# First-tile weight slabs written back as bf16 by SyncE, twelve casting copies moved to the second tile, and earlier seam loads in a hybrid decoder layer

## The diff under test

The internal tensor `wb` grows from 16 to 34 slabs. In the first tile SyncE writes each of the 18 scan slabs from its SBUF buffer to `wb` in bf16 as soon as it has landed, one ahead of the ride before it; a refill of such a buffer now also waits for that write. In tiles 1 to 3 these slabs are read from `wb`. The casting copies from float32 to `wb` are now 12 (`G00` to `G11`), all in the scan of tile 1, one in each of the slots 0 to 11; the first tile reads all its slabs from `wcat`, and `P11a`, `P11b`, `O0` and `O1` are always read from there. The loads that take the buffers of the output slabs are issued before the seventh convolution head of the seam (`n == 6`) instead of after the eighth. The cached keys and values: piece 0 is loaded at the start of the seam and used in it (`n == 5`), piece 1 is loaded at `n == 6` and used in slot 0, slot 1 has none, and the pieces 2 to 7 stand in the slots 2 to 7. Some semaphores are renamed (`pT_out`, `pT_in` to `pT_moved`; `yaT_out`, `ya2_in` to `yaT_moved`); those places are left out here.

```diff
--- before.py
+++ after.py
@@ -215,7 +215,7 @@
     pool_s_d, ssm_s_d, spx_d = dout("pool_s", 112, 1024), dout("ssm_s", 128, 32768), dout("spx", 18 * 128, 512)
 
 
-    wb_d = TT(nc.dram_tensor("wb", [16 * 128, 4096], BF16, kind="Internal"), 4096)
+    wb_d = TT(nc.dram_tensor("wb", [34 * 128, 4096], BF16, kind="Internal"), 4096)
 
     def dkeep(name, cols, dtype, rows=128):
         return TT(nc.dram_tensor(name, [rows, cols], dtype, kind="Internal"), cols)
@@ -371,28 +371,40 @@
                 slab(("O%d" % cb, t), 4 + SLABS.index("O%d" % cb))
     loaded = [0]
 
+    def kept(key):
+
+        return key[0] in SLABS[:18] and key[1] == 0
+
+    def keep_out(key):
+        return at("keep%d_out" % (slab_no[key] % NSLAB), *key)
+
+    def sp_keep(e, name):
+        key = (name, 0)
+        e.wait_ge(*slab_at(key))
+        e.dma(wb_d.a(SLABS.index(name) * 128 * 4096, [1, 4096]), slab_of(key).a(0)).then_inc(*mark("keep%d_out" % (slab_no[key] % NSLAB), *key, by=16))
+
     def load_slabs(e, upto):
 
         while loaded[0] <= min(upto, len(slab_list) - 1):
             n = loaded[0]
             key, index = slab_list[n]
             if n >= NSLAB:
-                e.wait_ge(*filled(*slab_end.get(slab_list[n - NSLAB][0], ())))
+                old = slab_list[n - NSLAB][0]
+                e.wait_ge(*filled(*slab_end.get(old, ())))
+                if kept(old):
+                    e.wait_ge(*keep_out(old))
             src, row = wcat_d, index
-            row_ = SLABS.index(key[0]) - 18 if key[0] != "M" else -1
-            if row_ >= 0 and (key[1] or row_ >= 8):
-                src, row = wb_d, row_
-                e.wait_ge(*at("wb%d_out" % (row % 2), row))
+            if key[0] != "M" and key[1] and SLABS.index(key[0]) < 30:
+                src, row = wb_d, SLABS.index(key[0])
+                e.wait_ge(*(keep_out((key[0], 0)) if kept((key[0], 0)) else at("wb%d_out" % (row % 2), row)))
             e.dma(slabs[n % NSLAB].a(0), src.a(row * 128 * 4096, [1, 4096])).then_inc(*mark("slab%d_in" % (n % NSLAB), *key, by=16))
             loaded[0] = n + 1
 
     def cast_slab(e, row):
 
-        order = list(range(8, 16)) + list(range(8))
-        n = order.index(row)
-        if n >= 2:
-            e.wait_ge(*at("wb%d_out" % (order[n - 2] % 2), order[n - 2]))
-        e.dma(wb_d.a(row * 128 * 4096, [1, 4096]), wcat_d.a((22 + row) * 128 * 4096, [1, 4096])).then_inc(*mark("wb%d_out" % (row % 2), row, by=16))
+        if row >= 20:
+            e.wait_ge(*at("wb%d_out" % (row % 2), row - 2))
+        e.dma(wb_d.a(row * 128 * 4096, [1, 4096]), wcat_d.a((4 + row) * 128 * 4096, [1, 4096])).then_inc(*mark("wb%d_out" % (row % 2), row, by=16))
 
     def next_slab(e, *key):
 
@@ -1294,6 +1306,8 @@
                     pe_sS_yT(e, GROUPS[t - 1][-1])
                 if n == 3 and t == 0:
                     pe_ride(e, "BC0")
+                if n == 5 and 2 <= t:
+                    pe_cache(e, t, -1)
                 if n in (5, 6) and t == 0:
                     pe_norm(e, "mem", n - 5)
             if old and (n < 4 if not new else 2 <= n < 6):
@@ -1334,6 +1348,8 @@
                     act_ride(e, "BC0")
                     for j in range(2):
                         act_norm(e, "mem", j)
+                if n == 5 and 2 <= t:
+                    act_cache(e, t, -1)
                 if n in (6, 7) and t == 0:
                     act_hT(e, "mem", n - 6, mhT, 256)
             if old and (n < 4 if not new else 3 <= n < 7):
@@ -1374,6 +1390,8 @@
                 if n == 3 and t == 0:
                     for j in range(2):
                         dve_mean(e, "mem", j)
+                if n == 5 and 2 <= t:
+                    dve_cache(e, t, -1)
                 if n in (4, 5) and t == 0:
                     dve_norm(e, "mem", n - 4, mnw_bc, at("mnw_in"))
             m = n - 1 if new else n
@@ -1397,11 +1415,18 @@
 
     def pool_seam(e, t):
         new, old = t < 4, t > 0
+        if new and t >= 2:
+            pool_cache(e, t, 0)
         if new and old:
             sample_done(e, t - 1)
         for n in range(8 if new else 6):
             if new:
+                if old and n == 6:
+                    for cb in range(2):
+                        next_slab(e, "O%d" % cb, t - 1)
                 pool_chead(e, t, n)
+                if t >= 2 and n == 6:
+                    pool_cache(e, t, 1)
                 if n == 4 and t == 0:
                     for j in range(2):
                         pool_root(e, "mem", j)
@@ -1410,34 +1435,34 @@
             m = n - 1 if new else n
             if old and 2 <= m < 6:
                 pool_out(e, t - 1, m - 2)
-        if old:
+        if old and not new:
             for cb in range(2):
                 next_slab(e, "O%d" % cb, t - 1)
         if not new:
             return
         next_slab(e, "X0", t)
         next_slab(e, "ZS0", t)
-        if t >= 2:
-            pool_cache(e, t, 0)
         if t == 0:
             pool_mem(e)
         sample_out(e, t - 1)
         pool_hsd(e, t, 0)
         pool_xdd(e, t, 0)
 
+    CACHE_AT = {-1: 0, 0: 1, 2: 2, 3: 3, 4: 4, 5: 5, 6: 6, 7: 7}
+
     def pe_cache(e, t, s):
-        if s < 8 and t == 2:
-            pe_sK(e, s)
-        if s < 8 and t == 3:
-            pe_sV(e, s)
+        if s in CACHE_AT and t == 2:
+            pe_sK(e, CACHE_AT[s])
+        if s in CACHE_AT and t == 3:
+            pe_sV(e, CACHE_AT[s])
 
     def act_cache(e, t, s):
-        if s < 8 and t == 2:
-            act_sK(e, s)
+        if s in CACHE_AT and t == 2:
+            act_sK(e, CACHE_AT[s])
 
     def dve_cache(e, t, s):
-        if s < 8 and t == 3:
-            dve_sV(e, s)
+        if s in CACHE_AT and t == 3:
+            dve_sV(e, CACHE_AT[s])
 
     def pe_slot(e, t, g, j):
         s = g * 4 + j
@@ -1676,14 +1701,12 @@
 
     def pool_slot(e, t, g, j):
         s = g * 4 + j
-        if t >= 2 and 1 <= s < 8:
-            pool_cache(e, t, s)
+        if t >= 2 and s in (1, 3, 4, 5, 6, 7):
+            pool_cache(e, t, max(2, s))
         if j < 3:
             pool_xdd(e, t, s + 1)
-        if t == 0 and s % 2 == 0:
-            cast_slab(e, 8 + s // 2)
-        if t == 1 and s < 12 and s % 3 < 2:
-            cast_slab(e, s // 3 * 2 + s % 3)
+        if t == 1 and s < 12:
+            cast_slab(e, 18 + s)
         if g == 3 and j < 3:
             pool_hsd(e, t, s + 1)
         if j == 0:
@@ -3288,12 +3311,17 @@
         sp_rows(e, 0)
         e.wait_ge(*freed("nt", "s", 0))
         e.dma(shT_d.a(0), hTs.a(0)).then_inc(*mark("shT_out", by=16))
-        sp_ride(e, "BC0")
-        sp_ride(e, "X0")
-        sp_ride(e, "ZS0")
+        for n, name in enumerate(RIDE[:3]):
+            sp_keep(e, name)
+            if n:
+                sp_ride(e, RIDE[n - 1])
+        sp_ride(e, RIDE[2])
         sp_mem(e)
-        for name in RIDE[3:]:
-            sp_ride(e, name)
+        for n, name in enumerate(RIDE[3:]):
+            sp_keep(e, name)
+            if n:
+                sp_ride(e, RIDE[n + 2])
+        sp_ride(e, RIDE[17])
         for t in range(4):
             if t == 1:
                 e.dma(bass.AP(pool_s_d.h, 0, [[7 * 1024, 16], [1024, 7], [1, 1024]]),
```

More of the change, by code:

```diff
@@ L1027, in act_yT @@
         if g and t == 2:
-            e.wait_ge(*(at("pT_out") if g == 3 else filled("ks", 7)))
+            e.wait_ge(*(at("pT_moved", "out") if g == 3 else filled("ks", 7)))
         if g and t == 3:
@@ L1143, in dve_grp @@
                 if g == 3 and t == 3:
-                    e.wait_ge(*at("yaT_out"))
+                    e.wait_ge(*at("yaT_moved", "out"))
             else:
@@ L2569, in sp_pT_out @@
         e.wait_ge(*freed("spT"))
-        e.dma(spt_d.a(0), sm.pT.a(0)).then_inc(*mark("pT_out", by=16))
+        e.dma(spt_d.a(0), sm.pT.a(0)).then_inc(*mark("pT_moved", "out", by=16))
     def sp_sV_first(e):
-        e.wait_ge(*at("pT_out"))
+        e.wait_ge(*at("pT_moved", "out"))
         e.wait_ge(*filled("p", 2, 2, 7))
-        e.dma(sm.pTv.a(0), spt_d.a(0)).then_inc(*mark("pT_in", by=16))
+        e.dma(sm.pTv.a(0), spt_d.a(0)).then_inc(*mark("pT_moved", "in", by=16))
         e.wait_ge(*filled("p", 2, 1, 7))
@@ L2583, in sp_sV_last @@
         e.wait_ge(*freed("vo", 7))
-        e.dma(sya_d.a(0), sm.yaT.a(0)).then_inc(*mark("yaT_out", by=16))
+        e.dma(sya_d.a(0), sm.yaT.a(0)).then_inc(*mark("yaT_moved", "out", by=16))
     def pe_sV(e, m):
@@ L2590, in pe_sV @@
         e.wait_ge(*at("cb_in", 3, m))
-        e.wait_ge(*at("pT_in"))
+        e.wait_ge(*at("pT_moved", "in"))
         for sub in range(2):
@@ L3062, in sp_tail @@
                 e.wait_ge(*filled("o", 3, i8))
-            e.wait_ge(*at("yaT_out"))
-            e.dma(sm.ya2.a(0), sya_d.a(0)).then_inc(*mark("ya2_in", by=16))
+            e.wait_ge(*at("yaT_moved", "out"))
+            e.dma(sm.ya2.a(0), sya_d.a(0)).then_inc(*mark("yaT_moved", "in", by=16))
             e.wait_ge(*filled("yo", 3, 15))
@@ L3091, in pe_tproj @@
         if b == 2:
```

(2 more changed lines are left out.)

## What the kernel has to compute

```python
def _layer(x, hist_pool, hist_conv, h0, mem_k, mem_v, pos0, norm_w, w_in, ...):
    h = _rmsnorm(x, norm_w)
    proj = jnp.einsum('bld,de->ble', h, w_in)                    # 1024 x 12320
    u_pool, z_pool, z_ssd, xbc, dt_raw, q, z_att, gate_logits = jnp.split(proj, _split_points(), axis=-1)
    y_pool = _pool_mixer(pool_ext, pos0, w_pool_grp, pool_scale) * jax.nn.silu(z_pool)
    xbc_c = jax.nn.silu(_causal_dwconv(conv_ext, conv_w, conv_b))
    y_ssm, h_new = _ssd_scan(xs, dt, A, Bm, Cm, h0)              # chunks of 128 tokens
    y_ssd = _rmsnorm(y_ssm * jax.nn.silu(z_ssd), ssd_norm_w)
    y_att = _mem_attention(q, mem_k, mem_v) * jax.nn.silu(z_att)
    merged = (gates[:, :, 0] * (y_pool @ w_pool_out)
              + gates[:, :, 1] * (y_ssd @ w_ssd_out)
              + gates[:, :, 2] * (y_att @ w_att_out))
    return x + merged @ w_out, ...

def reference(...):
    # prompt group: memory keys and values are computed from mem_prompt
    # sample group: 128 sequences of 8 tokens, cached keys and values (256 rows each)
    xp, sp, sc, ss = _layer(xp, hp0, hc0, hs0, mk, mv, 0, *lw)
    xs, sp, sc, ss = _layer(xs, state_pool[l], state_conv[l], state_ssm[l], cache_mem_k[l], cache_mem_v[l], PAST_LEN, *lw)
```

## Where the time went without the edit

| what | value |
|---|---|
| time, median of 3 runs | 1716.04 us (1696.66 to 1731.66) |
| the profiled execution | 1686.24 us, span of its slowest core 1684.7 us |
| PE busy | 1367.4 us, 81% of the span |
| DVE, ACT, POOL busy | 60%, 47%, 34% |
| mean granted TensorE clock, by core | 0.931 to 0.937 |
| software DMA queue (GpSimd's) | 187.51 MB, 55.5% of 16 engines' span |
| hardware DMA queue (SyncE's) | 88.57 MB, 15.9% |
| HBM | 360.76 MB read, 54.43 MB written |
| `s_cb` pieces, issue to landing | median 9.2 us (keys), 8.9 us (values) |
| the sample's products with `s_cb` in tile 2 | first at 922.3 us, last at 1036.7 us, 256 of 166 ns |
| the same in tile 3 | first at 1309.4 us, last at 1423.6 us, 256 of 166 ns |

### One profiled run, no edit

One profiled execution on the slowest core, in us unless ns is written; L12 is line 12 of the kernel. 1 busy time (PEld: TensorE's weight loads), 2 busy tenths in 40 slices (PEclk: granted clock), 3 DMA queues, 4 the chain that ended last, 5 costly groups with the idle time before them and its releaser, 6 DMA issues.

```text
span 1684.7 us, 30018 instructions; the slowest of 8 cores (1669.5 to 1684.7 us)
## 1 busy us (share of the span) xinstructions
PE 1367.4 (81%) x9074; PEld 709.6 (42%) x9074; DVE 1017.2 (60%) x1611; ACT 794.3 (47%) x1570; POOL 567.1 (34%) x775
## 2 busy tenths in 40 slices
PE   3888989888885888776886967889886867899984
PEld 2444555433442444332343434444443434455543
DVE  4566876563775777543385755865467656864433
ACT  3565665342463765322354654652255454653220
POOL 5132344223232344533222432443213333353301
PEclk9999999998997999988997989999999888999997
DMA  9797998965689797667658686427849778238744
GB/s 192 141 174 139 154 159 143 176 209 160 166 172 135 126 138 138 212 215 252 212 133 158 125 159 115 101 87 258 280 153 187 134 132 150 49 107 295 241 163 163
DMA packets 76310, 278.00 MB, mean 165 GB/s; under 512 B 14186, under 2 KB 21482, under 8 KB 56938
## 3 DMA queue, kind: packets, MB, share of 16 engines
q0 software_dynamic: 29056, 187.51, 55.5%
q1 hardware_dynamic: 47098, 88.57, 15.9%
HBM read 360.76 MB, written 54.43 MB: 246 GB/s over the span
## 4 chain that ended last, share of the span: by engine, by line
PE 40%; DMA 23%; DVE 15%; issue 10%; ACT 5%; POOL 4%; SPq 1%; DVEq 1%; ACTq 0%; POOLq 0%
PE psb L106 34%; PE psb L105 5%; DMA slab<-wcat 5%; DMA s_cb<-cv 4%; DMA s_cb<-ck 4%; DVE cacc L134 4%; DMA s_h0n<-sts 3%; DMA ssm_s<-s_h0n 2%; DMA s_xin<-spx 2%; DVE t L124 2%; PE psb L109 2%; DMA xt<-xp 1%; SPq L156 1%; DVE xdt L124 1%; DVE s_cacc L134 1%
## 5 line engine op out<-in xcount | busy, mean ns | idle before, releaser
L106 PE MATMUL psb<-hT,slab 128*128 128x512 bf16 x2560 | 614.6, 392 | 34.0 <-DVE gtmp L134 11.0
L106 PEld LDWEIGHTS psb<-hT,slab 128*128 128x128 bf16 x2560 | 252.0, 101 | 327.6 <-issue 76.3
L134 DVE SCALAR_TENSOR_TENSOR cacc<-cext,cwT,cacc 128x512 f32<-128x512 f32 x288 | 245.1, 857 | 31.2 <-ACT cext L121 10.5
L124 POOL TENSOR_TENSOR xdd<-xdt,ecd 128x512 bf16<-128x512 bf16 x64 | 70.0, 1094 | 320.0 <-DVE xdt L124 266.2
L106 PE MATMUL psb<-slab,hT 128*128 128x512 bf16 x512 | 124.4, 390 | 34.7 <-DMA slab<-wcat 19.0
L134 DVE SCALAR_TENSOR_TENSOR MT<-E,CBm 128x512 bf16<-128x512 f32 x128 | 95.9, 762 | 84.4 <-ACT E L121 83.6
L121 ACT ACTIVATE gt<-psb 128x512 f32<-128x512 f32 x96 | 56.6, 596 | 152.0 <-PE psb L106 152.0
L121 ACT ACTIVATE cacc<-psb,cbT,cwT 128x512 f32<-128x512 f32 x96 | 75.0, 781 | 93.4 <-PE psb L106 87.8
L106 PE MATMUL psb<-ysT,slab 128*128 128x512 bf16 x512 | 117.9, 389 | 0.1
L124 DVE TENSOR_TENSOR s_h0n<-s_h0n,psb 128x512 f32<-128x512 f32 x64 | 43.3, 684 | 104.5 <-PE psb L106 54.0
L124 POOL TENSOR_TENSOR s_h0n<-s_h0n,s_cdg 128x512 f32<-128x512 f32 x64 | 68.3, 1074 | 78.8 <-ACT s_h0b L121 78.7
(11 more groups left out here) (312 smaller groups left out, 2533.2 us busy)
## 6 DMA issues: line engine op xcount, KB each, us to landing
slab<-wcat POOLq DMA_DIRECT2D x84, 1024.0 KB, 13.4
slab<-wb POOLq DMA_DIRECT2D x62, 1024.0 KB, 7.5
wb<-wcat POOLq DMA_DIRECT2D x16, 1024.0 KB, 18.8
s_h0n<-sts SPq DMA_DIRECT2D x64, 256.0 KB, 5.8
ssm_s<-s_h0n SPq DMA_DIRECT2D x64, 256.0 KB, 6.5
xt<-xp SPq DMA_DIRECT2D x22, 512.0 KB, 7.5
s_cb<-ck POOLq DMA_DIRECT2D x16, 512.0 KB, 9.2
s_cb<-cv POOLq DMA_DIRECT2D x16, 512.0 KB, 8.9
```

The costliest lines, as they stand in the source:

```text
L106: return self.e.matmul(out, lhsT=lhsT, rhs=rhs, start=start, stop=stop)
L124: return Dry() if self.e is None else self.e.tensor_tensor(out=out, in0=in0, in1=in1, op=op)
L134: return Dry() if self.e is None else self.e.scalar_tensor_tensor(out=out, in0=in0, scalar=scalar, in1=in1, op0=op0, op1=op1)
```

## A guess before measuring

The prediction took TensorE as busiest engine, waiting for DMA where the change acts (80 us). Cache pieces -36, slab waits -10, clock -3 and first tile +7 summed to -42 us, 1674 us, range 1644 to 1704.

## Timing with the edit

The kernel now needs 1.3% less time.

The changed kernel took 1673.14 us (median of 4 runs, 1670.31 to 1714.11). Its ratio to the kernel before is 0.9868, 95% interval 0.984 to 0.9896, so it is faster by 1.3%, about 22 us. The prediction's 1674 us looks exact beside this median, but it was reckoned as 42 us down from a median of 1716.04 us that held disturbed executions; the ratio puts the kernel before near 1695 us, so the match is luck, and what the change gave is 22 us.

A forecast was written before the change was run, and what follows sets the result against it.

The forecast's parts named there:

- Cache pieces: In tiles 2 and 3, 36 of the 52 us that TensorE waits for key and value pieces go away.
- Slab waits: TensorE's waits for slabs shrink by 10 us; the longest, 16.3 us ahead of tile 1's scan, loses about half.
- First tile: 18 writes of 1 MB, 54 us of all DMA engines, add 7 us to the path, since TensorE has slack there.
- the forecast's strongest way to end slower: Write-backs hold the first tile's refills 3 us each, 54 us; the cache chain gives back only 25 us; about 1745 us.
- Four more casts in tile 1: The four casting copies added in tile 1 are hidden and cost no time.
- Clock: Fewer TensorE pauses in two stretches give some granted clock back, 3 us in the sum.

## Review

### Why the prediction had the direction right and the size too large

The main cause of the measured outcome is that tiles 1 to 3 read the 18 scan slabs as bf16 (tiles are counted from 0). Below, the stage of a tile runs from the start of the merge of the tile before to the start of its own merge, as the mean of eight cores in one profiled execution; the end is what follows the last of these. With the bf16 reads and their write-backs taken out, and everything else of the change left in, the kernel went from 0.9868 to 1.0215 of the kernel before. With them alone put into the kernel before, the stages of tiles 2 and 3 were shorter by 24.7 and 25.2 us, and the whole was 0.9895, not to be told from the whole change at 0.9868. What the rest of the change adds to that kernel nearly cancels: 33.5 us won in the first tile (342.5 to 309.0) and 3.9 in tile 1, 23.1 lost in tiles 2 and 3 and 9.2 at the end.

The forecast was 42 us faster, to 1674 us, and gave a gain above 2% the larger chance (0.58); measured were 22 us, 1.3%. That the measured median, 1673.14 us, lies beside 1674 is luck: the forecast was counted down from 1716.04 us, and the ratio puts the kernel before near 1695.

- **A term put at nothing: the step that failed.** The change also sends `O0`, `O1`, `P11a` and `P11b` back to float32 reads, and the sum of the forecast has no term for it. The end grew from 170.1 to 179.1 us. With these four cast as well, the end was 170.0 us and the stage of tile 3 was 369.1 us for 374.8, so 15 us are shown. Two looser pairs suggest more. In tiles 2 and 3 the kernel with the write-backs alone, where these slabs are bf16, is 15.4 us shorter (770.6 for 786.0) than the changed kernel with the old order of pieces. Without write-backs, the kernel before with the new order of pieces is 15.8 us shorter there (805.2 for 821.0) than the changed kernel. Each pair also differs in the casts of the first two tiles and in the seam's loads, which were not separated. TensorE's waits for the sample's states go the same way: 48.0 us in the changed kernel, 35.5 before, 34.9 with the write-backs alone. The missing term is 15 to 25 us, and the forecast overshot by 20.
- **Cache pieces, forecast -36 us: the wait was foreseen, the cure and the worth were not.** TensorE's waiting for the pieces fell from 52.0 to 9.2 us (core 3), further than the 36 us forecast. The forecast put the new order and the shorter slab loads into one term and left pieces 3 to 7 their tight chain. The runs part the two: 26.7 us of waits are left with the new order alone in the kernel before (about 15 us faster, 0.9911), 12.9 with the write-backs and bf16 reads alone, and 9.1 in the changed kernel with the old order, which was no slower (0.984). Two cures for one wait don't add up: once the slab loads ahead of a piece are short, moving the piece brings nothing, and in tile 3 the old order was 6.3 us shorter. The two stages got 26.8 us shorter for 42.8 us less waiting, since 12.5 us more waiting for the sample's states came in the same two tiles.
- **Slab waits, forecast -10 us: the waits fell about so, the time did not follow.** They went from 30.9 to 18.7 us on core 3, and 9.4 us of what is left fall at the end, where it was 2.7 before and four slabs are float32 again. The wait of 16.3 us ahead of tile 1's scan fell to 1.1 us, not to half, yet the stage of tile 1 is only 4.4 us shorter, and with the write-backs alone, where this wait is gone too, 0.5 us (384.0 for 384.5). Why is open.
- **First tile, forecast +7 us: the size was right, its make-up was not seen.** It grew by 6.9 us, and without the write-backs it took 301.5 us, so they cost 7.5 us there. But put beside the eight casts that the first tile had, the write-backs cost 40.4 us. That they cost little in the change is due to the casts having left: with the old order of the pieces and the casts moved, the first tile took 311.4 us, with casts and write-backs together 342.5. The forecast said that TensorE has slack there; the one without slack is GpSimd, which waited 51.1 us for write-backs in that kernel, close to the 54 us of the forecast's strongest way to end slower, and 15.2 us in the changed one (core 3).
- **Four more casts in tile 1, forecast hidden: true only beside the bf16 reads.** Tile 1's stage was 380.1 us in the changed kernel, and 420.8 us with the same casts beside float32 reads, where GpSimd waited 31.7 us for them (core 5; 20.1 on core 3).
- **Clock, forecast -3 us: not told apart.** The mean granted clock was 0.931 to 0.937 before and 0.934 to 0.943 after. On core 3 it was 0.92 for 0.90 from 700 to 1120 us and 0.96 for 0.94 from 1120 to 1510 us; what that gave was not separated from the waits.

Casting those four slabs too is no plain repair: with the four casts at the end of tile 1's scan the kernel took 0.9937 of before. They delayed a small load of the sample's scan to 27.75 us, where it lands in 5.4 to 6.7. GpSimd waited 26.2 us for it instead of 4.3, and the stage of tile 2 grew by 21.3 us.

What stays open: in the kernel with the write-backs alone, tile 1's stage gained nothing (384.0 us for 384.5) though its scan slabs were bf16. What the earlier loads of the seam are worth by themselves was not tried.

### What to carry to other kernels

A wait that ends on a small transfer can belong to the large ones ahead of it in the same queue; before crediting a reordering, ask what the wait would be with those transfers shorter, and count only one of two cures. Go through a diff for everything that changes its source or type, also the few loads near the end, where nothing hides a longer one. Bulk copies for later use are cheap only in a stretch whose DMA engines and whose issuing engine have room, so keep them away from other bulk copies and from small transfers that open a serial stage. Compare a transfer's median only between the same stretches of two kernels: a kernel that has fewer easy transfers shows a longer median though none of them got slower.

### What the runs showed of the hardware that I had not expected

- Copies of 1 MB stretch each other strongly. Casting copies landed in 13.0 us (median, core 7; 13.5 on core 3) beside bf16 slab reads and in 26.4 us (core 5; 24.2 on core 3) beside float32 ones. Write-backs from SBUF landed in 10.8 and 12.3 us (cores 7 and 3) with the casts elsewhere and in 18.5 us (core 3) beside them.
- Write-backs on SyncE's hardware queue lengthened the float32 loads on GpSimd's software queue, in the first 320 us of two kernels with no casts there, from 11.2 to 14.1 us (core 3) and from 11.0 to 13.9 us (core 0); the second queue was no second path.
- A small load of the sample's scan took 27.75 us instead of 5.4 to 6.7 when the DMA engines were 0.96 busy instead of 0.41.
